# Fetched rows of the expert stage: from eight slots to fifteen, with the router's weights loaded head by head

## The diff under test

The ring of fetched rows has fifteen slots: the eight of before, six more where the second half of the whole `w_peer_q` and its neighbours lay, and one in the place of the tables (causal mask and rotary tables), which are used only before the pipeline. The per-slot semaphores `freed` go; GpSimd looks up which column sat in the slot and waits for a count of columns done by that column's reader (`u_done`, `v_added`, `v_mixed`). The router's weights are loaded one head at a time (512 KB, 1024 pieces of 512 bytes) into two places in turn, for each of tiles 1 to 4 anew; tile 0 uses four places. So 40 loads of a head stand for two loads of the whole. A load waits until TensorE has used the head before it in the same place, and TensorE waits before each head. The index keys get two buffers in place of eight (they had been loaded two ahead already). The plan of steps gives the routers 14 to 16 steps (10 for the last) in place of 7 to 10 (7), the choice of the best keys other steps, and the attention over them 14 in place of 15 for each sequence. Some semaphores are merged to make room.

```diff
-        rope_a = sb("rope_a", [P, 2, NTILE, 8])
-        rope_b = sb("rope_b", [P, 2, NTILE, 16])
-        causal = sb("causal", [P, SEQ + 384])
+        tables = sb("tables", [P, SEQ + 384 + 48 * NTILE])
+        causal = tables[:, 0:SEQ + 384]
+        rope_a = tables[:, SEQ + 384:SEQ + 384 + 16 * NTILE].rearrange("p (s t k) -> p s t k", s=2, t=NTILE)
+        rope_b = tables[:, SEQ + 384 + 16 * NTILE:].rearrange("p (s t k) -> p s t k", s=2, t=NTILE)
...
-        NRING = 8
-        ring = Region(KEPT_END, KEPT_END + KD * D).view(NRING, D)
+        X_END = 7816
+        EXTRA = 6
+        ring = [Region(KEPT_END + r * D, KEPT_END + KD * D).view(D) for r in range(8)]
+        ring += [Region(X_END + r * D, KEPT_END).view(D) for r in range(EXTRA)]
+        ring.append(tables[:, 0:D])
+        NRING = len(ring)
...
-        X_END = 14720
-        mixer = Region(X_END, KEPT_END)
+        mixer = Region(X_END + EXTRA * D, KEPT_END)
...
-        w_pq = X.view(KD, D)
+        w_q = [X.view(KD, P) for _ in range(2)]
+        w_q += [Region(X_END + r * D, KEPT_END).view(KD, P) for r in range(2)]
...
-        kidx = [X.view(NPG, DI) for _ in range(NB)]
+        kidx = [X.view(NPG, DI) for _ in range(2)]
...
-        freed = [sem(f"freed{r}") for r in range(NRING)]
...
+        fetched = [None] * (2 * NCOLS)
+        for x in range(NCOLS):
+            fetched[fetch_u(x)] = ("u", x)
+            fetched[fetch_v(x)] = ("v", x)
+
+
+        def head_place(t, h):
+            return h % 4 if t == 0 else h % 2
+
+        def head_loads(t, h):
+            place = head_place(t, h)
+            return sum(head_place(x, y) == place for x in range(t + 1) for y in range(PH) if (x, y) <= (t, h))
...
-        chain_a = [("c0b", 0, 54, MC), ("r1", 54, 62, MR), ("c1", 62, 106, MC), ("idx_in", 106, 107, 1), ("idx", 116, 160, NB * MI), ("rows", 160, 164, 6),
-                   ("y0", 164, 167, 3), ("top0", 167, 178, 10), ("r2", 178, 188, MR), ("c2", 188, 230, MC), ("top1", 230, 260, 20),
-                   ("r3", 260, 268, MR), ("c3", 268, 308, MC), ("top2", 308, 345, 34), ("sel", 345, 348, 4), ("a_init", 348, 349, 2), ("y1", 349, 351, 3)]
-        at = 358
+        chain_a = [("c0b", 0, 54, MC), ("r1", 54, 68, MR), ("c1", 68, 108, MC), ("idx_in", 108, 109, 1), ("idx", 116, 166, NB * MI), ("rows", 166, 170, 6),
+                   ("y0", 170, 172, 3), ("r2", 174, 190, MR), ("c2", 190, 232, MC), ("top1", 232, 260, 24),
+                   ("r3", 260, 274, MR), ("c3", 274, 312, MC), ("top2", 312, 352, 40), ("sel", 352, 355, 4), ("a_init", 355, 356, 2), ("y1", 356, 358, 3)]
+        at = 364
         for b in range(NB):
             if b == NB - 2:
                 chain_a.append(("y2", at, at + 2, 3))
                 at += 2
-            chain_a.append((f"a{b}", at, at + 15, MA))
-            at += 15
-        chain_a += [("lat", at, at + 1, 2), ("mixS", at + 2, at + 5, 4), ("r4", at + 5, at + 12, MR), ("c4", at + 12, at + 27, MC),
+            chain_a.append((f"a{b}", at, at + 14, MA))
+            at += 14
+        chain_a += [("lat", at, at + 1, 2), ("mixS", at + 2, at + 5, 4), ("r4", at + 5, at + 15, MR), ("c4", at + 15, at + 30, MC),
...
-            def load_w_pq():
-                sp.dma_start(w_pq[:], a["w_peer_q"].rearrange("(c p) n -> p c n", p=P)).then_inc(S["w_pq_in"], 16)
+            def load_head(t, h):
+                place = head_place(t, h)
+                hold(sp, S["head_up"], PH * t + h + 1 - (4 if t == 0 else 2) if t or h >= 4 else 0)
+                sp.dma_start(w_q[place][:], a["w_peer_q"][:, h * P:(h + 1) * P].rearrange("(c p) n -> p c n", p=P)).then_inc(S[f"w_q_in{place}"], 16)
...
-            load_w_pq()
+            for h in range(PH):
+                load_head(0, h)
...
+            def route(t):
+
+                load_head(t, 0)
+                load_head(t, 1)
+                for j in range(MR):
+                    yield
+                    if 6 <= j < 6 + PH - 2:
+                        load_head(t, j - 4)
...
                     if j == 5:
                         hold(sp, S["i_rows"], 5)
-                        load_w_pq()
...
-                hold(pool, freed[r], f // NRING)
-                pool.indirect_dma_start(ring[:, r, :], None, a[table], bass.IndirectOffsetOnAxis(ap=experts[:, t, n:n + 1], axis=0)).then_inc(landed[r], 16)
+                if f >= NRING:
+                    table_, x = fetched[f - NRING]
+                    if table_ == "u":
+                        pool.wait_ge(S["u_done"], x + 1)
+                    elif on_dve(x):
+                        pool.wait_ge(S["v_mixed"], x - pe_rows(x) + 1)
+                    else:
+                        pool.wait_ge(S["v_added"], pe_rows(x) + 1)
+                pool.indirect_dma_start(ring[r][:], None, a[table], bass.IndirectOffsetOnAxis(ap=experts[:, t, n:n + 1], axis=0)).then_inc(landed[r], 16)
...
-                f = fetch_v(pe_ends(t)[1])
-                act.wait_ge(freed[f % NRING], f // NRING + 1)
+                act.wait_ge(S["v_added"], pe_rows(pe_ends(t)[1]) + 1)
...
-                    v.scalar_tensor_tensor(ring[:, r, :], ring[:, r, :], 1.0, hbuf[:, t % 2, :], ALU.mult, ALU.mult,
-                                           accum_out=acts[:, t % 2, n:n + 1]).then_inc(freed[r], 1)
+                    v.scalar_tensor_tensor(ring[r][:], ring[r][:], 1.0, hbuf[:, t % 2, :], ALU.mult, ALU.mult,
+                                           accum_out=acts[:, t % 2, n:n + 1]).then_inc(S["u_done"], 1)
...
-                pe.wait_ge(S["w_pq_in"], 16 * (1 if t < 2 else 2))
                 for h in range(PH):
+                    place = head_place(t, h)
+                    pe.wait_ge(S[f"w_q_in{place}"], 16 * head_loads(t, h))
                     for c in range(KD):
-                        last = te.matmul(ps[3 + 2 * (h // 4)][:, (h % 4) * P:(h % 4 + 1) * P], w_pq[:, c, h * P:(h + 1) * P], h2T[:, c, :], start=(c == 0), stop=(c == KD - 1))
-                    if h % 4 == 3:
-                        last.then_inc(S["q_up"], 1)
+                        last = te.matmul(ps[3 + 2 * (h // 4)][:, (h % 4) * P:(h % 4 + 1) * P], w_q[place][:, c, :], h2T[:, c, :], start=(c == 0), stop=(c == KD - 1))
+                    last.then_inc(S["head_up"], 1)
...
-                    pe.wait_ge(S["scaled_row"], pe_rows(m) + 1)
+                    pe.wait_ge(S["v_scaled"], pe_rows(m) + 1)
                     for c in range(KD):
-                        last = te.matmul(ps[6 + c // 4][:, (c % 4) * P:(c % 4 + 1) * P], ring[:, r, c * P:(c + 1) * P], ident[:], is_transpose=True,
+                        last = te.matmul(ps[6 + c // 4][:, (c % 4) * P:(c % 4 + 1) * P], ring[r][:, c * P:(c + 1) * P], ident[:], is_transpose=True,
                                          start=(m == first and c % 4 == 0), stop=(m == final), skip_group_check=True)
-                    last.then_inc(freed[r], 1)
+                    last.then_inc(S["v_added"], 1)
...
```

More of the change, by code:

```diff
@@ L223, in program @@
         i_all = X.view(NPG + 1, NTOK)
-        X = Region(KD * D, X_END)
+        X = Region(0, X_END)
         k_s = X.view(NPG + 1, P)
@@ L264, in program @@
             "idx_scored", "idx_relu", "idx_summed", "w_diag", "w_bcast", "compact", "uk_turned", "uk_ready", "q_lat", "qabs_ready",
-            "sk_in", "sk_turned", "skT_ready", "w_out_in", "w_out_s_in", "g_ffn_in", "w_pq_in",
+            "sk_in", "sk_turned", "skT_ready", "w_out_in", "g_ffn_in", "w_q_in0", "w_q_in1", "w_q_in2", "w_q_in3", "head_up",
             "scored", "biased", "exped", "p_turned", "pT_ready", "attended", "normed_o", "o_turned", "oT_ready", "o_up", "mixed",
-            "f_sum", "f_mean", "f_root", "h_row", "h_turned", "h2T", "q_up", "q_kept", "routed", "s_kept", "f_centered", "f_exped", "chosen",
-            "dotted", "gelu", "wts", "scaled_row", "accT", "accT_s", "y_turned", "y_added", "y_out",
-            "b_made", "pe_in", "c_in0", "c_in1", "c_in2", "pe_sq", "c_turned", "c_ready", "nope", "squared", "reduced", "b_scored", "b_evac",
+            "h_row", "h_turned", "h2T", "q_kept", "routed", "s_kept", "f_centered", "f_exped", "chosen",
+            "u_done", "v_scaled", "v_added", "v_mixed", "dotted", "gelu", "wts", "accT", "accT_s", "y_turned", "y_added", "y_out",
+            "made", "pe_in", "c_in0", "c_in1", "c_in2", "pe_sq", "c_turned", "c_ready", "nope", "squared", "reduced", "b_scored", "b_evac",
             "b_mean", "b_root", "bm_part", "bm_turned", "bm_diag", "bm_all", "b_centered", "b_exped", "b_weighted", "bo_scaled", "bo_turned", "bo_kept",
-            "kidx_in0", "kidx_in1", "kidxT_made", "i_turned", "i_ready", "i_scored", "i_evac", "i_summed", "i_rows", "i_kept", "i_chosen", "i_back", "sel_made", "sel_kept",
-            "a_made", "k_in", "v_in", "q_blk", "k_turned", "k_ready", "a_scored", "a_evac",
+            "kidx_in0", "kidx_in1", "i_turned", "i_ready", "i_scored", "i_evac", "i_summed", "i_rows", "i_kept", "i_chosen", "i_back", "sel_kept",
```

(52 more changed lines are left out.)

## The computation

```python
PEER_HEADS, N_KEYS, PEER_TOPK, PEER_BLOCK, D_MODEL = 8, 128, 16, 128, 1024
def block(xb):                                        # 128 tokens
    q = (xb @ w_peer_q).reshape(PEER_BLOCK, PEER_HEADS, 2, D_KEY // 2)
    s = jnp.einsum('thpd,hpnd->thpn', q, peer_sub_keys)
    sv, si = lax.top_k(s, PEER_TOPK)
    cand = (sv[:, :, 0, :, None] + sv[:, :, 1, None, :]).reshape(..., PEER_TOPK * PEER_TOPK)
    cv, ci = lax.top_k(cand, PEER_TOPK)
    e = take(si[:, :, 0], ci // PEER_TOPK) * N_KEYS + take(si[:, :, 1], ci % PEER_TOPK)
    g = jax.nn.softmax(cv, axis=-1)
    act = jax.nn.gelu(jnp.einsum('td,thkd->thk', xb, peer_u[e]))
    return jnp.einsum('thk,thkd->td', g * act, peer_v[e])
```

## Where the time went without the edit

| | us |
|---|---|
| median of three runs | 2512.65 (2505.29 to 2522.68) |
| the profiled execution's own time | 2510.52 |
| its span from the first to the last instruction | 2508.7 |
| TensorE matmul busy | 1863.8 (74%) |
| VectorE busy | 1676.1 (67%) |
| GpSimd busy | 1307.2 (52%) |
| ScalarE busy | 983.9 (39%) |

### One profiled run, no edit

One profiled execution on the slowest core, in us unless ns is written; L12 is line 12 of the kernel. 1 busy time (PEld: TensorE's weight loads), 2 busy tenths in 40 slices (PEclk: granted clock), 3 DMA queues, 4 the chain that ended last, 5 costly groups with the idle time before them and its releaser, 6 DMA issues.

```text
span 2508.7 us, 29851 instructions
## 1 busy us (share of the span) xinstructions
PE 1863.8 (74%) x9369; PEld 1368.0 (55%) x9369; DVE 1676.1 (67%) x3528; ACT 983.9 (39%) x1606; POOL 1307.2 (52%) x1156
## 2 busy tenths in 40 slices
PE   4888499992978878959878877686768756485467
PEld 2444366661666556747556755454556545364356
DVE  0434557557759866786989798998767876447642
ACT  1222333411654543435545555443434333333246
POOL 0000000007757866665777677556646777547775
PEclk9999656796998978878969989688789776685557
DMA  6000300109989999898999898898999999969998
GB/s 214 10 5 5 85 2 1 68 1 330 383 293 352 339 347 317 312 379 287 344 347 354 309 361 318 292 324 308 347 342 344 362 379 369 328 224 345 395 399 332
DMA packets 280493, 680.92 MB, mean 271 GB/s; under 512 B 69714, under 2 KB 122323, under 8 KB 280339
## 3 DMA queue, kind: packets, MB, share of 16 engines
q0 software_dynamic: 165888, 604.05, 65.4%
q1 hardware_dynamic: 109346, 65.56, 9.1%
q10 hardware_dynamic: 5104, 9.45, 1.2%
HBM read 675.19 MB, written 3.76 MB: 271 GB/s over the span
## 4 chain that ended last, share of the span: by engine, by line
PE 29%; POOL 20%; DVE 18%; DMA 9%; issue 9%; SPq 7%; ACT 3%; DVEq 2%; ACTq 1%; POOLq 0%
POOL region L564 20%; DMA region<-in_peer_v,region 6%; DVE region L1390 6%; PE ps L1428 4%; PE ps L1839 3%; SPq L449 3%; PE ps L1588 3%; SPq L442 3%; PE ps L1651 2%; PE ps L1548 2%; DVEq L934 2%; DVE region L1297 2%; DVE stat L1294 2%; PE ps L1520 2%; PE ps L1529 2%
## 5 line engine op out<-in xcount | busy, mean ns | idle before, releaser
L564 POOL DMA_INDIRECT region<-in_peer_u,region x576 | 651.1, 1130 | 822.9 <-PE ps L1548 568.7
L1839 PE MATMUL ps<-ident,region 128*128 128x128 f32 x3760 | 648.0, 330 | 343.4 <-ACT region L923 333.1
L1390 DVE SCALAR_TENSOR_TENSOR region<-region 128x1024 f32<-128x1024 f32 x576 | 702.2, 1223 | 289.4 <-DMA region<-in_peer_u,region 274.6
L564 POOL DMA_INDIRECT region<-in_peer_v,region x576 | 655.9, 1139 | 362.6 <-PE ps L1839 200.8
L923 ACT ACTIVATE region<-region 128x1024 f32<-128x1024 f32 x470 | 538.3, 1147 | 749.7 <-DMA region<-in_peer_v,region 746.9
L1839 PEld LDWEIGHTS ps<-ident,region 128*128 128x128 f32 x3760 | 530.7, 170 | 478.8 <-ACT region L923 388.5
L1651 PE MATMUL ps<-w_uk_s,region 128*128 128x512 f32 x544 | 281.5, 643 | 1.6 <-ACT region L799 1.6
L1402 DVE SCALAR_TENSOR_TENSOR xall<-region,xall 128x1024 f32<-128x1024 f32 x106 | 136.3, 1286 | 32.5 <-DMA region<-in_peer_v,region 25.1
L1651 PEld LDWEIGHTS ps<-w_uk_s,region 128*128 128x128 f32 x544 | 102.7, 210 | 78.2 <-issue 75.7
L1428 PE MATMUL ps<-region 128*128 128x512 f32 (+1 forms) x320 | 129.9, 567 | 11.4 <-ACT region L597 11.4
L1428 PEld LDWEIGHTS ps<-region 128*128 128x128 f32 x320 | 64.1, 202 | 76.7 <-issue 63.2
(11 more groups left out here) (285 smaller groups left out, 2533.7 us busy)
## 6 DMA issues: line engine op xcount, KB each, us to landing
region<-in_cache_b_ckv SPq DMA_DIRECT2D x128, 128.0 KB, 7.7
region<-in_peer_u,region POOLq DMA_INDIRECT x576, 6.5
region<-in_peer_v,region POOLq DMA_INDIRECT x576, 6.5
region<-in_w_peer_q SPq DMA_DIRECT2D x2, 4096.0 KB, 18.2
region<-in_cache_a_k SPq DMA_DIRECT2D x128, 64.0 KB
region<-in_cache_a_v SPq DMA_DIRECT2D x128, 64.0 KB
region<-in_w_in ACTq DMA_DIRECT2D x3, 2048.0 KB, 21.4
region<-in_w_out SPq DMA_DIRECT2D x4, 1024.0 KB, 16.7
```

Of the source, the lines that this page charges most:

```text
L564: pool.indirect_dma_start(ring[:, r, :], None, a[table], bass.IndirectOffsetOnAxis(ap=experts[:, t, n:n + 1], axis=0)).then_inc(landed[r], 16)
L1390: v.scalar_tensor_tensor(ring[:, r, :], ring[:, r, :], 1.0, hbuf[:, t % 2, :], ALU.mult, ALU.mult, accum_out=acts[:, t % 2, n:n + 1]).then ...
L1839: last = te.matmul(ps[6 + c // 4][:, (c % 4) * P:(c % 4 + 1) * P], ring[:, r, c * P:(c + 1) * P], ident[:], is_transpose=True, start=(m == ...
```

## Forecast, written ahead of the run

The prediction took the fetches to bound the kernel from 600 us on; -65 us (ring), +45 us (head loads), +5 us (TensorE's waits) made -15 us, and fewer router collisions -25 us: 2488 us, 8 times in 10 between 2435 and 2535.

## Measured

The kernel now needs 1.3% more time.

| | before | after |
|---|---|---|
| median us | 2512.77 (2502.92 to 2528.06, 10 runs) | 2544.16 (2533.72 to 2568.95, 10 runs) |
| ratio to before | | 1.0131, 95% interval 1.009 to 1.0171 |
| profiled execution: span | 2508.7 | 2544.7 |

The change makes the kernel 31 us slower. Lines of the page after: the busy times, the two large DMA queues (packets, MB, share of 16 engines' span), the router's projection on TensorE, and the loads of its weights.

The account below looks back on a forecast made before the run.

Parts of the forecast that it names:

- the routers' longer share of steps: In the routers: more steps make them collide less, taking the forecast from -15 us to -25 us.
- the deeper ring hides most, and I leave 5 us: At TensorE's waits for heads, which have about 5 us to land in: 5 us of cost left after the ring's hiding.
- The way to the other side: Heads queue behind fifteen rows, each pair costs TensorE 8 us in four routers, packets 60 us: 2555 us; over 1% slower: 0.18.
- The ring's gain: In the fetches from 600 us on: fewer waits for slots win 65 us of 115 us idle DMA time.
- The small pieces: On the DMA engines: 40 head loads, 20 MB in 512-byte packets against 8 MB, add 45 us.
- VectorE's full stretch: At 1600 us, where VectorE was busy for 97.38 of 100 us: its own limit stays after the change.

## Looking back

### Why the prediction was wrong: the late heads, not the ring

The forecast was 2488 us, 25 us faster, with a range of 2435 to 2535 us; measured was 2544.16 us. It took the fetches as the bound, a gain of 65 us from the ring, 45 us of cost for the smaller pieces in which the router's weights are loaded, 5 us for TensorE's waits for them, and 10 us gained by the routers' longer share of steps.

**What the main cause is.** In the changed kernel TensorE stops in each router for weights of a head that have not landed. Each of the last six heads is asked for only when TensorE is done with the head two back; in the first router the third head's load was issued at 717.28 us, landed 13.4 us later, and TensorE stood for 12.97 us. In the second router already the first two heads were late, since 2 MB of pages were ahead of them in the same queue. With the 32 loads of the later tiles left out (the routers then multiply with what lies in the two places and pick other experts, as many), the kernel took 2461.45 us, 83 us less. With the loads made into places that nobody reads, so with all their traffic but without TensorE's waits, and thirteen slots, it took 2490.51 us, and with the waits and the same thirteen slots 2546.15 us: 56 us are the waits, give or take some 15 us by the intervals of the two ratios. Without the waits the change would have made the kernel faster, at 0.9917 of the time before.

**The step that failed: "the deeper ring hides most, and I leave 5 us".** The waits cost 56 us. The prediction had the mechanism, that heads have about 5 us to land in, and held it against one head at a time. The trace shows waits of up to 18.3 us: the third head of the first router took 13.4 us to land, and the first two of the second router 27 us, behind 2 MB of pages. And the ring hid nothing of it in sum: the stretches in which the routers run took 513 us with eight slots and 516 us with fifteen. In the second router TensorE stopped for 18.30 us, fetches went on for some 10 us of it until all slots were full, and GpSimd then waited 16.80 us. In the whole run GpSimd's waits for slots, which the change was to remove, were 303 us before and 327 us after; without the later head loads they were 244 us.

**The way to the other side.** The prediction named heads that queue behind fifteen rows in flight, with a time of 2555 us, and gave 0.18 to a kernel slower by over 1%. Its mechanism is what happened. That its time is near is in part luck: 8 us for each pair of heads in four routers are 128 us, which with its 60 us for small packets and 65 us gained gives some 2636 us, and 8 us for each router give 2540 us; 2555 us comes out of neither. Measured were 56 us for the waits and at most 29 us for the traffic.

**The ring's gain was sized well.** The prediction gave 65 us. Eight slots in place of fifteen, all else as changed, took 2593.29 us, 49 us more, and the gain lies in the columns outside the routers' stretches (1470 us with eight slots, 1416 us with fifteen). Against the new plan in the kernel before (2513.83 us, eight slots and whole weights), fifteen slots without the later head loads took 52 us less; a part of that is one load of the whole 4 MB that is also gone. Thirteen slots did as well as fifteen (2546.15 and 2544.16 us), so nearly all of the gain lies in the first five slots more.

**The small pieces cost less than thought.** The prediction took 45 us for 12.6 MB more in pieces of 512 bytes. Their time on the DMA engines was about that or more: the page queue had 228 us of work before, 280 us after, and 221 us without the 32 loads. But at most 29 us show in the time, for all 32 loads. Why the rest doesn't show is not measured; the DMA share was 0.94, so some of it can have run in time that was idle.

**The plan of steps gained nothing.** Alone in the kernel before it gave a ratio of 1.0019 (0.9992 to 1.0045), where 10 us of gain were forecast because the routers collide less. They do: their stretches took 432 us in that run's profiled execution, where they were 452 us. But the other columns took 1475 us, where they were 1443 us. VectorE's full stretch stayed, as the prediction said: after the change it was busy for 97.09 of 100 us from 1600 us.

**The sum with measured terms.** From the kernel before, the plan alone added 1 us, fifteen slots without the later head loads took off 52 us, the loads unread (with thirteen slots) added 29 us, TensorE's waits for them 56 us, and the last two slots took off 2 us. That is 31 us slower, as measured, but since each run starts where the last one ends, it must come out; what checks it from outside are the 49 us for the ring and the routers' stretches. The DMA share after (0.94) is the same as before and hides both sides: against the plan alone, the columns outside the routers' stretches took 59 us less and the routers 84 us more.

The Trainium skill has in DMA: Bandwidth & Descriptors, Rules for kernel authors, "Issue the DMA early, do compute, wait on its semaphore late". By that rule, the trace agrees in direction: with four places for heads, so that they are asked for four heads ahead, the kernel took 2522.44 us, 24 us less than with two places and the same thirteen slots. But it is still 0.45% slower than before (1.0016 to 1.0075), as TensorE's waits for heads in the profiled runs fell from 84.7 us to 44.8 us only.

What stays open is how the last 29 us divide into bytes and SyncE's queue standing at a head while page loads wait behind it. In the run with unread heads TensorE waited 62.0 us at the latent pages against 25.1 us in the changed kernel, and of what its execution took longer than the one without the loads only 7 us fell in the routers' stretches, which points to the queue; no run separates them.

### What to carry to other kernels

When buffers are freed by cutting a resident load into pieces that are fetched again just in time, price the wait for each piece at the moment it is asked for, with all that is ahead of it in its queue, and not at the median landing time. A deeper ring bridges a stop only as long as its slots last: compare its length in time with the longest stop, not with the mean, and look whether it gains where the stop is; here it gained elsewhere. And where a stage's idle share is the same before and after, look for a gain and a loss that cancel, by timing stretches between the same columns.

### What the runs showed of the hardware

- Issuing one head load (1024 pieces of 512 bytes) took SyncE's queue 0.37 us in the median, but 11.8 us for the second one behind 2 MB of pages and 16.2 us for one behind loads of `w_out`; landing took 3.7 to 37.4 us, median 7.2 us. With thirteen slots the median was 7.8 us with heads that TensorE waits for and 19.1 us with unread heads, in a run whose DMA share in the first two routers' stretches was 1.03 and 1.03 against 0.91 and 0.86.
- A stop costs more than its length. TensorE's clock was granted at 1.00 from 745 to 755 us, and a head's 16 matmul records took 2.05 us; after the 12.97 us of waiting it was granted at 0.50 (the lower of its two levels, 1.2 GHz) from 730 to 735 us, and the head took 3.79 us.
- With more fetches in flight TensorE waited longer for other loads. Its wait for pages of the sparse attention in the profiled runs was 28.3 us with eight slots before, 22.0 us with eight slots in the changed kernel, but 63.4 us with fifteen, and 55.9 us with fifteen and no later head loads (46.9 us with thirteen). The ring's gain of some 50 us is net of that.
- A fetch itself hardly lands later with more of them in flight: 6.9 us for `peer_u` and 7.0 us for `peer_v` in the median with fifteen slots, against 6.5 us before.
